# A decoder layer on eight cores: the page maximum through TensorE, the attention norm by pairs of heads

## The chip, the cores and the metric

The kernel runs on the eight cores of one Trainium2 chip, the same program on each. No core sends anything to another. The metric is the device time of the slowest core in microseconds (us); a measured time is one execution of the whole program, launch to end.

## The reference

One layer of a hybrid decoder for 512 prompt tokens and for 8 single tokens that are decoded against 4096 cached positions each (32 pages of 128).

```python
z = rmsnorm(h, g_mix) @ w_in                 # 2048 -> 5120: q, k, v, u, v_g, 1024 columns each
o = rmsnorm(attend(q, k, v, lam), g_sub) * (1 - lam_init)     # norm over the 128 values of a head
    # attend: 8 heads, two softmax maps of 64 dimensions each with an ALiBi bias;
    # (softmax(s1) - lam * softmax(s2)) @ v; the decoded token over 4096 cached rows and itself
sg = gelu(z_u) * (tril(w_s) @ rmsnorm(gelu(z_g), g_v) + b)    # per group of 128 columns
h = h + concat([o, sg]) @ w_out              # 2048 -> 2048
h = h + square(relu(rmsnorm(h, g_ffn) @ w_up)) @ w_down       # 2048 -> 8192 -> 2048
h = h + (p @ w_ple_proj) * sigmoid(rmsnorm(h, g_ple) @ w_ple_gate)
y = rmsnorm(h, g_final)
```

All is float32, and the new keys, values and gate rows are results too.

## The kernel before

Each core owns 64 prompt tokens and one decoded token (65 columns, TO), and works out the keys of all 512 prompt tokens itself. Where float32 on PE is too slow, an operand is split into a high part (written by ScalarE, ACT, as a rounded copy, `w_hi`) and the rest (VectorE, DVE, `w_lo` = whole - high), and three matmuls replace one.

The order of PE's work, which is written out by hand and is also the order of the weights' transfers:

1. Eight units for the queries and eight for the gate's `u` (`unit`, 16 matmuls of 128 x 129 each, one slab of weights of 1 MB each).
2. Eight key units (`keys(h)`, split operands). Behind each come the scores of the head before it and the transposed weights of the head before that (`turn_weights`). VectorE meanwhile splits the weights, adds the bias, and scores the cached key pages against the decoded query (`score`: a product and a reduction over a 128 x 1024 page). The pages are gathered by POOL, through a ring of six places, 32 key pages and then 32 value pages.
3. Eight units for the gate's values `v_g`.
4. Sixteen sums of inputs (`sum_inputs(ft)`, weights times inputs, four matmuls of 128 x 512), and between them the weighing of the 32 value pages (`weigh(g)`, four matmuls over a split page), by the table `weighed(ft)`, from `WEIGH_FROM` = 3 on. A page can be weighed once the softmax over the pages is there: `softmax_max` (bias and maximum over the pages, on each partition), the maximum over the 128 partitions, `softmax_shift`, the exponent on ACT, and its split into `probs_two`. VectorE moves each sum out (`sums_out`).
5. Eight value units (`unit(V0 + h)`), whose results are the attention's outputs too; VectorE moves them out (`values(h)`) and finishes the gate (`gated`).
6. The wide part: 160 slabs of 1 MB (w_out, w_up, w_down, the gate), in 320 pieces of two input tiles (`wide_piece(m)`, six matmuls of 65 x 512). Each piece is split by ACT and VectorE in a ring of three (`split_hi`, `split_lo`). The first pieces are those of w_out's gate half; the attention's half follows once its norm is done: `norm_squares`, `norm_sums`, `norm_roots`, `norm_scale` are put at pieces 3, 4, 5 and 6, and the split of the result (`mix_hi(2)`, `mix_lo(2)`) at piece 8.

A slab lies in one of eight places of SBUF. SP issues the transfers in order, each as soon as its place is free: for the wide part, when VectorE has split the two pieces of the slab that lay there (semaphore `wlo_done`); before, when PE has ended the group. Three of the places lie where the pages were.

The names of the diff's wait counts: `max_part` (the maximum per partition is there), `max_ready` (over all partitions), `shifted`, `probs_ready`, `on_sq`, `on_ss`, `on_root`, `on_step`, `attn_ready` (the steps of the attention's norm), `acc_left` (a PSUM bank is free), `s_left` (the scores' bank `ps_s` is free).

Of the kernel before, what the change touches and what calls it, by code (L numbers as in the profile page):

```python
# [18 lines left out]
F32 = mybir.dt.float32  # L19
# [8 lines left out]
P = 128  # L28
# [4 lines left out]
G = 8  # L33
# [163 lines left out]


# [4 lines left out]
WEIGH_FROM = 3  # L203


def weighed(ft):

    return min(NPG, (5 * (ft - WEIGH_FROM + 1) + 1) // 2) if ft >= WEIGH_FROM else 0
# [46 lines left out]
def build_layer(nc, t_in, t_out):  # L255
    with ExitStack() as ctx:
# [51 lines left out]
        q_all = h_early.tensor("q_all", [P, H * QK])  # L308
        sc = h_early.tensor("sc", [P, SEQ])
# [23 lines left out]
        o_sq = o_late.tensor("o_sq", [P, H, TO])  # L333
        o_rs = o_late.tensor("o_rs", [P, H, TO])
# [29 lines left out]
        mx_part = top.tensor("mx_part", [P, 2 * H])  # L364
        mx_all = top.tensor("mx_all", [P, 2 * H])
# [55 lines left out]
        k_times_q, k_used, v_used = sem("k_times_q"), sem("k_used"), sem("v_used")  # L421
        s_biased, max_part, max_ready = sem("s_biased"), sem("max_part"), sem("max_ready")
# [60 lines left out]
        def _(sp):  # L483
# [42 lines left out]
            for s in range(OUT0 + 3, SLABS):  # L526
# [12 lines left out]
                if s == max(PAGE_SLOT_ENDS) + 8:  # L539
# [4 lines left out]
                    sp.wait_ge(attn_ready, 1)  # L544
# [14 lines left out]
        def _(pool):  # L559
# [74 lines left out]
            pool.wait_ge(max_part, 1)  # L634
            pool.partition_all_reduce(mx_all[:, :], mx_part[:, :], P, RMAX).then_inc(max_ready, 1)
# [13 lines left out]
        def _(pe):  # L649
# [91 lines left out]

            def sum_inputs(ft):
# [70 lines left out]


            pe.wait_ge(wt_ready, H)
            for ft in range(KT):
                sum_inputs(ft)
                for g in range(weighed(ft - 1), weighed(ft)):
                    weigh(g)
# [9 lines left out]
                if f == SLAB_K - 1 and i == 1:  # L829

                    pe.wait_ge(gv_summed, 1)
                    pe.wait_ge(s_left, H)
# [36 lines left out]

            def norm_sums():  # L870

                pe.wait_ge(on_sq, 1)
                pe.wait_ge(self_ready, 2)
                pe.wait_ge(gate_part, 2 + G)
                for half_h, bank in ((0, ps_s), (1, ps_t)):
                    ins = pe.matmul(bank[:, 0:H // 2 * TO], ones[:, :],
                                    o_sq[:, half_h * H // 2:(half_h + 1) * H // 2, :].rearrange("p h n -> p (h n)"),
                                    start=True, stop=True)
                ins.then_inc(on_ss, 1)

# [47 lines left out]
            def turn_group(e):  # L928
# [9 lines left out]
                if e >= 2:  # L938

                    pe.wait_ge(in_lo_done, len(MIX_PARTS) + e - 1)  # L940
                else:
                    pe.wait_ge(attn_ready, 1)
# [827 lines left out]
```

## Time and profile before

| | |
|---|---|
| median of 2 runs | 878.93 us (878.45 to 879.42) |
| the profiled execution | 878.45 us, span 876.7 us on its slowest core, core 1 |
| spans of cores 0 to 7 | 869.5, 876.7, 862.8, 872.2, 874.5, 867.6, 876.1, 869.8 us |
| busy share of the span on core 1 | PE 91%, DVE 72%, ACT 53%, POOL 15% |
| bytes moved on core 1 | 257.66 MB, 294 GB/s over the span |
| chain that ended last, by engine | PE 51%, DMA 28%, DVE 10%, ACT 6%, issue 5% |

The profile is of one execution, on core 1 unless another core is named. PE is TensorE's matmuls, DVE VectorE, ACT ScalarE, POOL GpSimd and SP the engine that issues the weights' transfers; SPq is its queue. A line such as L1568 is line 1568 of the kernel. In a row `out<-in` names the tensors; xN is the number of instructions that a row merges. "idle before <-X" is the time that the engine stood ahead of the instruction, and X what released it.

### The profile page before, as it was taken

The numbers are of one execution on the slowest core, as the hardware profiler recorded it, in microseconds if no ns is written. First come the engines' busy times: TensorE is split into PE (matmuls) and PEld (weight loads), VectorE is DVE, ScalarE is ACT, GpSimd is POOL, SyncE is SP. The second block draws the span as 40 slices with busy tenths as digits, with TensorE's granted clock in tenths as the row PEclk, the third lists the DMA queues.
The fourth block names the chain that finished last, engine by engine and source line by source line (L and its number), as shares of the span: only waits on it lengthen the run. The fifth ranks groups of instructions, "written<-read, shape, count | busy, mean of one in ns | idle before, by whom it ended". The sixth has DMA issues, their size and how long they took to land.

```text
span 876.7 us, 10687 instructions; the slowest of 8 cores (862.8 to 876.7 us)
## 1 busy us (share of the span) xinstructions
PE 800.8 (91%) x4232; PEld 530.4 (61%) x4232; DVE 633.3 (72%) x698; ACT 463.7 (53%) x541; POOL 129.9 (15%) x115
## 2 busy tenths in 40 slices
PE   4889999999859999879999989999999999999894
PEld 4879999999524459645555545555555545554442
DVE  2532789879476651589888878888878778787785
ACT  2422321202144430558877767777767667676774
POOL 2414332224145500000011011101000000000000
PEclk9999999999969999989999999999999999999998
DMA  8998985579958868969999999999999999999990
GB/s 234 282 280 264 320 269 178 190 223 316 336 185 263 263 216 280 306 239 321 342 344 345 320 321 342 341 342 326 345 344 341 329 335 347 341 331 339 342 354 26
DMA packets 42933, 257.66 MB, mean 294 GB/s; under 512 B 5006, under 2 KB 7182, under 8 KB 16642
## 3 DMA queue, kind: packets, MB, share of 16 engines
q1 hardware_dynamic: 33252, 222.47, 75.9%
q0 software_dynamic: 9632, 34.52, 12.4%
q8 instruction: 33, 0.54, 0.2%
q14 instruction: 16, 0.13, 0.1%
HBM read 255.90 MB, written 1.07 MB: 293 GB/s over the span
## 4 chain that ended last, share of the span: by engine, by line
PE 51%; DMA 28%; DVE 10%; ACT 6%; issue 5%; SPq 0%; ACTq 0%; DVEq 0%; POOL 0%
PE acc L922 20%; PE acc L699 11%; DMA weight_slot<-wide 10%; PE acc L681 8%; DVE w_lo L1568 6%; DMA weight_slot_keys<-wide 5%; ACT w_hi L1135 5%; PE acc L747 5%; DMA weight_slot_sums<-wide 3%; DMA weight_slot<-w_in 3%; DMA page<-cache_k,rows 2%; PE ps_n L767 2%; PE ps_o L767 2%; DMA weight_slot_pages<-wide 2%; DMA x_chunk<-x_chunk 1%
## 5 line engine op out<-in xcount | busy, mean ns | idle before, releaser
L1568 DVE TENSOR_TENSOR w_lo<-weight_slot,w_hi 128x1024 fp32r<-128x1024 f32 x150 | 183.6, 1240 | 45.2 <-ACT w_hi L1135 43.0
L1135 ACT ACTIVATE w_hi<-weight_slot 128x1024 fp32r<-128x1024 f32 x150 | 156.5, 1058 | 61.7 <-DMA weight_slot<-wide 33.9
L922 PE MATMUL acc<-w_hi,in_hi 128*65 128x512 f32 x384 | 155.7, 405 | 20.7 <-DVE w_lo L1568 20.4
L922 PE MATMUL acc<-w_hi,in_lo 128*65 128x512 f32 x384 | 152.7, 398 | 0.0
L922 PE MATMUL acc<-w_lo,in_hi 128*65 128x512 f32 x384 | 152.2, 396 | 0.0
L922 PE MATMUL acc<-w_hi,hid_hi 128*65 128x512 f32 x256 | 103.8, 406 | 8.4 <-DVE w_lo L1568 7.9
L681 PE MATMUL acc<-x_chunk,weight_slot 128*128 128x129 f32 x704 | 86.6, 285 | 19.8 <-DMA weight_slot<-w_in 19.7
L1568 DVE TENSOR_TENSOR w_lo<-weight_slot_pages,w_hi 128x1024 fp32r<-128x1024 f32 x72 | 89.4, 1255 | 18.5 <-ACT w_hi L1135 17.7
L922 PE MATMUL acc<-w_lo,hid_hi 128*65 128x512 f32 x256 | 100.6, 393 | 0.0
L922 PE MATMUL acc<-w_hi,hid_lo 128*65 128x512 f32 x256 | 100.6, 393 | 0.0
L922 PEld LDWEIGHTS acc<-w_hi,in_hi 128*65 128x65 f32 x384 | 52.5, 137 | 77.0 <-DVE w_lo L1568 37.6
L681 PEld LDWEIGHTS acc<-x_chunk,weight_slot 128*128 128x128 f32 x704 | 84.8, 201 | 21.9 <-issue 17.5
L1135 ACT ACTIVATE w_hi<-weight_slot_pages 128x1024 fp32r<-128x1024 f32 x72 | 75.9, 1059 | 30.5 <-PE acc L922 20.8
L922 PEld LDWEIGHTS acc<-w_hi,in_lo 128*65 128x65 f32 x384 | 52.5, 137 | 37.6 <-issue 1.6
L1568 DVE TENSOR_TENSOR w_lo<-weight_slot_keys,w_hi 128x1024 fp32r<-128x1024 f32 x50 | 62.4, 1259 | 13.0 <-ACT w_hi L1135 12.5
L922 PEld LDWEIGHTS acc<-w_lo,in_hi 128*65 128x65 f32 x384 | 52.8, 138 | 26.9 <-issue 1.4
L1568 DVE TENSOR_TENSOR w_lo<-weight_slot_sums,w_hi 128x1024 fp32r<-128x1024 f32 x48 | 57.6, 1222 | 12.6 <-ACT w_hi L1135 12.6
L644 POOL TENSOR_TENSOR relu_sq<-relu 65x512 f32<-65x512 f32 x16 | 23.9, 1496 | 288.0 <-ACT relu L1205 288.0
L922 PEld LDWEIGHTS acc<-w_hi,hid_hi 128*65 128x65 f32 x256 | 34.5, 135 | 48.9 <-DVE w_lo L1568 25.8
L1135 ACT ACTIVATE w_hi<-weight_slot_keys 128x1024 fp32r<-128x1024 f32 x50 | 52.7, 1059 | 21.2 <-PE acc L922 10.6
L1135 ACT ACTIVATE w_hi<-weight_slot_sums 128x1024 fp32r<-128x1024 f32 x48 | 49.8, 1057 | 18.8 <-DMA weight_slot_sums<-wide 10.5
L699 PE MATMUL acc<-x_hi,w_hi 128*128 128x258 f32 (+1 forms) x256 | 52.4, 286 | 1.4 <-issue 1.4
(242 smaller groups left out, 1101.3 us busy)
## 6 DMA issues: line engine op xcount, KB each, us to landing
weight_slot<-wide SPq DMA_DIRECT2D x75, 1024.0 KB
weight_slot_pages<-wide SPq DMA_DIRECT2D x36, 1024.0 KB, 12.3
weight_slot<-w_in SPq DMA_DIRECT2D x33, 1024.0 KB
weight_slot_keys<-wide SPq DMA_DIRECT2D x25, 1024.0 KB
weight_slot_sums<-wide SPq DMA_DIRECT2D x24, 1024.0 KB
x_raw<-x_rest SPq DMA_DIRECT2D x4, 770.0 KB, 11.3
weight_slot_keys<-w_in SPq DMA_DIRECT2D x3, 1024.0 KB
weight_slot_sums<-w_in SPq DMA_DIRECT2D x3, 1024.0 KB
```

The costliest lines, as they stand in the source:

```text
L644: pool.tensor_tensor(relu_sq[:, j % 2, :], relu[:, j % 2, :], relu[:, j % 2, :], ALU.mult).then_inc(relu_squared, 1)
L681: ins = pe.matmul(acc[:, bank, 0:cols], w[:, k, :], moving(k), start=(k == 0), stop=(k == KT - 1))
L699: ins = pe.matmul(acc[:, bank, 0:b - a], w[:, m % W_RING, at], x[:, k, a:b], start=(k == 0 and w is w_hi and x is x_hi), stop=(k == KT - 1 ...
L747: ins = pe.matmul(acc[:, bank, :], x[:, c, ft % SLAB_K * P:(ft % SLAB_K + 1) * P], wt[:, c, :, :].rearrange("p h n -> p (h n)"), start=(c ...
L767: ins = pe.matmul(bank[0:2 * H, :], probs_two[:, g, i, :, :].rearrange("p a c -> p (a c)"), v[:, (K_PIECES + g) % W_RING, i * BANK:(i + 1) ...
L922: ins = pe.matmul(acc[0:TO, bank, :], x[:, t, :], w[:, (V_PIECES + m) % W_RING, k * BANK:(k + 1) * BANK], start=(m == FIRST_PIECE[e] and k ...
L1135: act.activation(w_hi[:, m_all % W_RING, :], slot[slot_of(s)][:, at:at + PIECE], ACT.Copy).then_inc(whi_done, 1)
L1568: dve.tensor_tensor(w_lo[:, m_all % W_RING, :], slot[slot_of(s)][:, at:at + PIECE], w_hi[:, m_all % W_RING, :].bitcast(F32), ALU.subtract) ...
```

## The change

- The maximum over the partitions: POOL's `partition_all_reduce` goes. PE transposes the per-partition maxima (`turn_max`) ahead of the first sum of inputs, VectorE reduces them to one column and multiplies a piece of the identity by it (`softmax_max_all`), and PE spreads the diagonal to all partitions by a matmul with ones behind the first sum (`spread_max`); VectorE copies the result.
- The key pages are scored sooner: three pages instead of two late in the even heads, and bias and maximum after the seventh gate unit instead of the last.
- The first three value pages are split ahead of the exponent (ACT) and ahead of the first sum moved out and the shift (VectorE); the weighing begins at tile 2 and follows another table.
- The attention's norm: the 64 prompt columns go by pairs of heads, squares, sums, roots and scale of the first pairs between the value units, of the last two at pieces 0 to 4; the decoded token's eight columns follow alone. The first three wide pieces are split between the value units.

The diff without the declarations and the old functions' bodies, which stand above:

```diff
-WEIGH_FROM = 3
+WEIGH_FROM = 2
 def weighed(ft):
-    return min(NPG, (5 * (ft - WEIGH_FROM + 1) + 1) // 2) if ft >= WEIGH_FROM else 0
+    return (16 * (ft - WEIGH_FROM + 1) + 6) // 7 if ft >= WEIGH_FROM else 0
...
@@ POOL @@
-            pool.wait_ge(max_part, 1)
-            pool.partition_all_reduce(mx_all[:, :], mx_part[:, :], P, RMAX).then_inc(max_ready, 1)
...
@@ PE @@
+            def turn_max():
+                pe.wait_ge(max_part, 1)
+                pe.wait_ge(s_left, H)
+                turn(ps_s[0:2 * H, 0:P], mx_part[:, :]).then_inc(max_turned, 1)
+            def spread_max():
+                pe.wait_ge(max_diag, 2)
+                pe.matmul(ps_s[:, P:P + 2 * H], ones[0:2 * H, :], mx_diag[:, :], start=True, stop=True
+                          ).then_inc(max_spread, 1)
...
+            turn_max()
             pe.wait_ge(wt_ready, H)
             for ft in range(KT):
                 sum_inputs(ft)
+                if ft == 0:
+                    spread_max()
                 for g in range(weighed(ft - 1), weighed(ft)):
                     weigh(g)
...
+            def pair_sums(i):
+                pe.wait_ge(on_sq, i + 1)
+                if i == 0:
+                    pe.wait_ge(self_ready, 2)
+                if i == 1:
+                    pe.wait_ge(gate_part, 2 + G)
+                if i >= 2:
+                    pe.wait_ge(on_step, 2 * (i - 2) + 2)
+                pe.matmul((ps_s, ps_t)[i % 2][:, 0:P], ones[:, :],
+                          o_sq[:, 2 * i:2 * i + 2, :].rearrange("p h n -> p (h n)"), start=True, stop=True
+                          ).then_inc(on_ss, 1)
+            def sample_sums():
+                pe.wait_ge(on_sq, NORMS)
+                pe.wait_ge(on_step, 2 * (PAIRS - 2) + 2)
+                pe.matmul(ps_s[:, 0:H], ones[:, :], o_sq_one[:, :], start=True, stop=True
+                          ).then_inc(on_ss, 1)
             for h in range(H):
                 unit(V0 + h, E_V + h, head_cols(h), 2 * TO)
+                if h >= 2 and h % 2 == 0:
+                    pair_sums(h // 2 - 1)
...
             for m in range(PIECES):
                 wide_piece(m)
+                if m == 0:
+                    pair_sums(PAIRS - 1)
                 if m == NORMS_AT:
-                    norm_sums()
+                    sample_sums()
...
@@ ACT @@
+            split_values_hi(0, W_RING)
             act.wait_ge(shifted, 1)
             act.activation(probs[:, :, :], probs[:, :, :], ACT.Exp).then_inc(probs_ready, 1)
...
-            split_values_hi(0, W_RING)
...
-            mix_hi(0)
-            mix_hi(1)
+            pair_squares(0)
             for m in range(W_RING):
                 split_hi(m)
+            pair_roots(0)
+            pair_squares(1)
+            mix_hi(0)
+            pair_roots(1)
+            pair_squares(2)
+            mix_hi(1)
+            pair_roots(2)
+            pair_squares(3)
...
                 if m == SQUARES_AT:
-                    norm_squares()
+                    pair_roots(PAIRS - 1)
+                    sample_squares()
                 if m == ROOTS_AT:
-                    norm_roots()
+                    sample_roots()
...
@@ DVE @@
+            def softmax_max_all():
+                dve.wait_ge(max_turned, 1)
+                dve.wait_ge(p_ready, H)
+                dve.tensor_reduce(mx_col[:, :], ps_s[0:2 * H, 0:P], AX.X, ALU.max).then_inc(max_diag, 1)
+                dve.wait_ge(max_diag, 1)
+                dve.tensor_scalar(mx_diag[:, :], ident[0:2 * H, 0:2 * H], mx_col[:, :], None, ALU.mult
+                                  ).then_inc(max_diag, 1)
             def softmax_shift():
+                dve.wait_ge(max_spread, 1)
+                dve.tensor_copy(mx_all[:, :], ps_s[:, P:P + 2 * H]).then_inc(max_ready, 1)
...
-                score_pages(2 if h >= 1 else 1)
+                score_pages((3 if h % 2 == 0 else 2) if h >= 1 else 1)
                 keys(h)
...
                 score_pages(2 if g < 2 else 1)
-            score_pages(NPG)
-            softmax_max()
+                if g == G - 2:
+                    score_pages(NPG)
+                    softmax_max()
+            softmax_max_all()
...
+            split_values_lo(0, W_RING)
             sums_out(0)
             softmax_shift()
...
             sums_out(1)
+            dve.wait_ge(probs_hi_done, 1)
+            dve.tensor_tensor(probs_two[:, :, :, 1, :], probs[:, :, :].rearrange("p g (i c) -> p g i c", i=2),
+                              probs_two[:, :, :, 0, :].bitcast(F32), ALU.subtract).then_inc(probs_lo_done, 1)
             sum_keys()
...
+            def norm_scale(i):
+                dve.wait_ge(on_root, i + 1)
+                if i < PAIRS:
+                    hs, cols = slice(2 * i, 2 * i + 2), slice(1, TO)
+                    rs = o_rs[:, hs, :]
+                    sums = (ps_s, ps_t)[i % 2][:, 0:P].rearrange("p (h n) -> p h n", n=OWN)
+                else:
+                    hs, cols, rs, sums = slice(0, H), 0, o_rs_one[:, :], ps_s[:, 0:H]
+                dve.reciprocal(rs, rs).then_inc(on_step, 1)
+                dve.wait_ge(on_step, 2 * i + 1)
+                dve.scalar_tensor_tensor(rs, sums, SS_OVER, rs, ALU.is_lt, ALU.mult).then_inc(on_step, 1)
+                dve.wait_ge(on_step, 2 * i + 2)
+                dve.scalar_tensor_tensor(mix[:, hs, cols], o_all[:, hs, cols], scale_g[:, :], rs, ALU.mult, ALU.mult
+                                         ).then_inc(attn_ready, 1)
+            for h in range(H):
+                gated(h)
+                if h >= 4 and h % 2 == 0:
+                    norm_scale(h // 2 - 2)
+                values(h)
+                if h == 2:
+                    for m in range(W_RING):
+                        split_lo(m)
+                if h == 4:
+                    mix_lo(0)
+            mix_lo(1)
...
+                if m == SQUARES_AT:
+                    norm_scale(PAIRS - 2)
+                if m == SQUARES_AT + 1:
+                    norm_scale(PAIRS - 1)
                 if m == SCALED_AT:
-                    norm_scale()
+                    norm_scale(PAIRS)
```

## Rows read from the trace of the kernel before

**Rows 1.** The page, GB/s in 40 slices of the span, 21.9 us each.

```profile
GB/s 234 282 280 264 320 269 178 190 223 316 336 185 263 263 216 280 306 239 321 342 344 345 320 321 342 341 342 326 345 344 341 329 335 347 341 331 339 342 354 26
```

**Rows 2.** Stretches of core 1: busy time by engine, PE's granted clock, DMA share, GB/s.

```profile
195.00:245.00 50.00, 43.20 (x289) 34.55 (x287) 30.63 (x41) 8.12 (x21) 12.45 (x11) 0.96 0.99 328
245.00:300.00 55.00, 48.96 (x157) 21.43 (x157) 39.47 (x44) 27.65 (x30) 29.12 (x22) 0.91 0.68 223
336.00:360.00 24.00, 22.24 (x198) 22.03 (x197) 4.51 (x20) 3.68 (x5) 0.00 (x0) 1.00 0.81 270
...
500.00:600.00 100.00, 94.23 (x417) 52.49 (x416) 83.00 (x73) 72.45 (x80) 12.05 (x8) 1.00 1.00 336
```

**Rows 3.** Timeline of PE, 224 to 252: start, duration, instruction.

```profile
224.42 13.90 PE L747 MATMUL acc<-wt,weight_slot_keys 128*128 128x512 f32 x32
251.04 0.59 PE L767 MATMUL ps_n<-w_hi,probs_two 128*16 128x512 f32 x1 [12.72 <-DVE w_lo L1476]
```

**Rows 4.** The chain that ended last, 205 to 262: start, duration, what.

```profile
208.69 18.22 DMA page<-cache_k,rows
...
231.20 12.67 issue
...
255.74 0.44 PE ps_t L663 x4
256.18 3.44 PE acc L747 x8
259.61 0.47 PE ps_n L767 x2
```

**Rows 5.** Timeline of VectorE, 230 to 251.

```profile
244.30 0.69 DVE L1409 TENSOR_TENSOR probs<-probs,mx_all 128x512 f32<-128x512 f32 x1 [12.37 <-POOL mx_all L635]
244.91 1.99 DVE L1482 TENSOR_REDUCE g_ss<-g_sq 128x129 f32<-128x1032 f32 x1
246.81 0.75 DVE L1468 TENSOR_SCALAR xv<-acc,gains 128x512 f32<-128x512 f32 x1
```

**Rows 6.** Timeline of PE, 368.5 to 379.3: the seventh wide piece begins.

```profile
379.01 0.69 PE L922 MATMUL acc<-w_hi,in_hi 128*65 128x512 f32 x1 [4.45 <-DVE w_lo L1568]
```

**Rows 7.** VectorE's instructions by line and form: busy us, mean ns, idle before.

```profile
L1568 DVE TENSOR_TENSOR w_lo<-weight_slot,w_hi 128x1024 fp32r<-128x1024 f32 x150 | 183.6, 1240 | 45.2 <-ACT w_hi L1135 43.0
...
L1393 DVE TENSOR_REDUCE s_raw<-page 128x16 f32<-128x1024 f32 x32 | 39.0, 1220 | 1.1
...
L1598 DVE RECIPROCAL o_rs<-o_rs 128x520 f32<-128x520 f32 x1 | 3.4, 3396 | 0.0
...
L1254 DVE RECIPROCAL rstd<-rstd 128x129 f32<-128x129 f32 x1 | 1.0, 965 | 1.7 <-ACT rstd L962 1.7
```

**Rows 8.** Timeline of SP's queue: the issues of weight slabs, 311 to 390.

```profile
311.66 5.61 SPq L501 DMA_DIRECT2D weight_slot_pages<-wide  x2
...
358.27 0.33 SPq L501 DMA_DIRECT2D weight_slot_sums<-wide  x1
...
361.27 7.66 SPq L501 DMA_DIRECT2D weight_slot_pages<-wide  x3
378.98 8.18 SPq L501 DMA_DIRECT2D weight_slot<-wide  x3
```

**Rows 9.** Timelines of VectorE and PE in one key period, 129 to 141.

```profile
133.54 1.23 DVE L1319 TENSOR_TENSOR w_lo<-weight_slot,w_hi 128x1024 fp32r<-128x1024 f32 x1 [0.21 <-ACT w_hi L990]
...
134.87 0.29 DVE L1375 TENSOR_SCALAR mix_w<-lam_sel,row_r 128x128 f32<-128x128 f32 x1
...
138.80 1.05 PE L738 MATMUL ps_t<-mix_w,pr 128*128 128x128 f32 x8
```

**Rows 10.** Timeline of ScalarE, 244 to 252.

```profile
246.22 2.94 ACT L1088 ACTIVATE w_hi<-page 128x1024 fp32r<-128x1024 f32 x3
```

**Rows 11.** Timeline of VectorE, 320 to 412: the sample's last step.

```profile
363.71 0.18 DVE L1593 TENSOR_SCALAR o_all<-o_one 128x8 f32<-128x8 f32 x1
```

**Rows 12.** What PE waited for on core 4: us in total, times, longest.

```profile
PE ps_n L767 <- DVE w_lo L1476: 9.5, 1, 9.5
```

More of the change, by code:

```diff
@@ L196 @@
 SQUARES_AT, NORMS_AT, ROOTS_AT, SCALED_AT, PARTS_AT = 3, 4, 5, 6, 8
+PAIRS = H // 2
+NORMS = PAIRS + 1
 def wide_bank(e):
     return e if e < OUTS else e % 2 * 2
-WEIGH_FROM = 3
+WEIGH_FROM = 2
 def weighed(ft):
-    return min(NPG, (5 * (ft - WEIGH_FROM + 1) + 1) // 2) if ft >= WEIGH_FROM else 0
+    return (16 * (ft - WEIGH_FROM + 1) + 6) // 7 if ft >= WEIGH_FROM else 0
 assert weighed(KT - 1) == NPG
@@ L308, in build_layer @@
         q_all = h_early.tensor("q_all", [P, H * QK])
+        mx_map = h_early.again()
         sc = h_early.tensor("sc", [P, SEQ])
@@ L332, in build_layer @@
         o_all = o_late.tensor("o_all", [P, H, TO])
-        o_sq = o_late.tensor("o_sq", [P, H, TO])
-        o_rs = o_late.tensor("o_rs", [P, H, TO])
+        o_sq = o_late.tensor("o_sq", [P, H, OWN])
+        o_rs = o_late.tensor("o_rs", [P, H, OWN])
+        o_sq_one = o_late.tensor("o_sq_one", [P, H])
+        o_rs_one = o_late.tensor("o_rs_one", [P, H])
         gains = top.tensor("gains", [P, GAINS])
@@ L868, in _ @@
                     ins.then_inc(o_turned, 1)
[L870 to L879, printed above, removed]
             def wide_piece(m):
@@ L941, in turn_group @@
                 else:
-                    pe.wait_ge(attn_ready, 1)
+                    pe.wait_ge(attn_ready, NORMS)
                 for k in range(SLAB_K):
@@ L1091, in _ @@
             split_values_hi(0, W_RING)
+            act.wait_ge(shifted, 1)
+            act.activation(probs[:, :, :], probs[:, :, :], ACT.Exp).then_inc(probs_ready, 1)
+            act.wait_ge(probs_ready, 1)
+            act.wait_ge(w_turned, H)
+            act.activation(probs_two[:, :, :, 0, :], probs[:, :, :].rearrange("p g (i c) -> p g i c", i=2), ACT.Copy
+                           ).then_inc(probs_hi_done, 1)
             for ft in range(WEIGH_FROM, KT):
@@ L1141, in mix_hi @@
                 if a == 0:
-                    act.wait_ge(attn_ready, 1)
+                    act.wait_ge(attn_ready, NORMS)
                 else:
@@ L1555, in _ @@
             dve.wait_ge(gate_part, 2 + G)
-            for g in range(G):
-                gated(g)
-                values(g)
-                if g == 5:
-                    mix_lo(0)
-            mix_lo(1)
             def split_lo(m):
@@ L1569, in split_lo @@
                                   w_hi[:, m_all % W_RING, :].bitcast(F32), ALU.subtract).then_inc(wlo_done, 1)
-            for m in range(W_RING):
-                split_lo(m)
+            def norm_scale(i):
[23 more added lines that the diff above has]
+            mix_lo(1)
             dve.wait_ge(acc_left, GROUPS)
@@ L1593, in _ @@
             dve.tensor_scalar(o_all[:, :, 0], o_one[:, :], O_MAX, -O_MAX, ALU.min, ALU.max).then_inc(seq_done, 1)
-            def norm_scale():
-                dve.wait_ge(on_root, 2)
-                dve.reciprocal(o_rs[:, :, :], o_rs[:, :, :]).then_inc(on_step, 1)
-                dve.wait_ge(on_step, 1)
-                for i, bank in enumerate((ps_s, ps_t)):
-                    hs = slice(i * H // 2, (i + 1) * H // 2)
-                    dve.scalar_tensor_tensor(o_rs[:, hs, :], bank[:, 0:H // 2 * TO].rearrange("p (h n) -> p h n", n=TO),
-                                             SS_OVER, o_rs[:, hs, :], ALU.is_lt, ALU.mult).then_inc(on_step, 1)
-                dve.wait_ge(on_step, 3)
-                dve.scalar_tensor_tensor(mix[:, 0:H, :], o_all[:, :, :], scale_g[:, :], o_rs[:, :, :], ALU.mult,
-                                         ALU.mult).then_inc(attn_ready, 1)
             def add_group(e):
```

40 lines of the change are left out of this document (19 added, 21 removed).

## Prediction

> **What bounds the kernel now.** I read the slices of the span first, then the table of stretches, and only then the engines. In the second half the core's 16 DMA engines are full: 320 to 354 GB/s in every slice from the nineteenth on but the last [rows 1], share 1.00 [rows 2]. There the 160 wide weight slabs of 1.05 MB come in, one per 3.1 us (1.05 MB by 336 GB/s), and PE needs less for one. So what comes early in the span counts for the end only by moving the moment from which this stream never pauses again. Before that moment the share is 0.68 in 245 to 300 and 0.81 in 336 to 360 [rows 2]: the eight places in SBUF are full, and PE is late in freeing them. What makes PE late? Two gaps are seen. PE runs the first four sums of inputs without a break from 224.42 to 238.3 and then stands until 251.04 [rows 3]. The chain of waits says for whom: the last key page needs 18.22 us to land, and from 231.20 on comes 12.67 us of "issue" [rows 4], which is POOL's partition reduction; the shift that waits for it starts at 244.30 [rows 5], 13.1 us after the partial maximum. The second gap is the 4.45 us ahead of the seventh wide piece, at 379.01 [rows 6]; VectorE is then in a reciprocal of 3.40 us [rows 7]. The queue of SP shows the price: the eleventh wide slab is issued at 368.6 (361.27 + 7.66 - 0.33), the twelfth only at 378.98 [rows 8].
>
> The profiled execution is this kernel's 878.45 us run, 1.75 us over its span of 876.7; the median of the two runs is 0.5 us above it. All sums below are on core 1, in its trace's time; the end is carried over to the other cores at the close.
>
> **The maximum: what goes, what comes.** The 13.1 us on POOL go. In their place come one transpose, a reduce over 16 x 128, a product with a 16 x 16 piece of the identity, a matmul and a copy of 128 x 16. The transpose costs at most the 0.44 us that four of them take [rows 4]; I take 0.35 with its wait. The small VectorE operations have no row of their size: above, 1.99 us for a reduce of eight times the length [rows 5]; below, 0.29 us for a 128 x 128 operation [rows 9]. Between 0 and 2 us each, they lie under the first sums (three at 3.47, 13.90 by 4 [rows 3]) and cost nothing; without that cover it would be their own length, some 1 us in all. A rule speaks against this move: the Trainium skill, "GPSIMD Engine Reference", section Engine selection, gives a reduction along the partitions to GPSIMD and not to VectorE. The 13.1 us above don't bear it out at this size; by it this part would gain nothing, which is a rival below.
>
> *The new wait.* PE now waits for the partial maximum ahead of all sums, so whatever makes it late holds up everything queued on PE. It must come by 226, not 231.2. For that each even head takes one page more on VectorE, three in all, each two passes over 128 x 1024 of some 1.22 us [rows 7]. Is there room? In a key period the mixing weights end at 135.16 (134.87 + 0.29) and PE asks for them at 138.80 [rows 9]: 3.6 us. VectorE has only 0.21 us to spare per period (its wait ahead of the split at 133.54 [rows 9]), so the lateness adds up: 2.4 after head 2, 4.4 after head 4, 6.3 after head 6. It passes 3.6 once, at head 5, by some 0.4 us, and is 1.2 us late for the weights of head 7. I take 1.5 us lost on PE; the bounds are 0 and all three pages, 7.3. The last key page is then asked for at about 202 instead of 208.69; with the same 18.2 us it is there at 220.5, the maximum at 224.6, while PE ends the gate units at 225.9 (224.42 + 1.5). Should it land at 226.9 as now, PE waits 5 us.
>
> *The chain after it.* Sums start at 226.3 (225.9 and the transpose). VectorE and ScalarE now split value pages 0 to 2 ahead of the shift and the exponent. ScalarE: gelu and square of the last group until 227.7, three splits of 2.94 us [rows 10], 230.7; VectorE's last split 1.24 later [rows 7], 232; one sum moved out 0.75, the copy, the shift 0.69 [rows 5]: 233.8. From the end of the shift the order is g_ss 1.99, a sum moved out 0.75 [rows 5] and the low half of the weights, of the shift's size, 0.7; the key sums are now behind it: 237.3. PE has three sums and the spread done at 236.8 (226.3 + 10.4 + 0.1). So the first page is weighed at 237.4, with a wait of 0.6 us. After three pages (each two such pairs of 0.47 [rows 4], 2.8 us), the fourth sum (3.47) and the transposes (0.44) PE is at 244.1, where it is now at 256.18 [rows 4]: 12.1 us. I take 12 (bounds 6 to 13.5). Weighing from tile 2 on adds no work; PE has no other gap there now (48.96 us busy of 55 in 245 to 300, the rest being the wait until 251.04 [rows 2, 3]), and 2.3 pages per sum instead of 2.5 ask less of the page ring. POOL, freed of the reduction, fetches value pages 6 and on from about 230, not 251.
>
> **The norm by pairs.** Removed from VectorE's path inside the wide pieces: the 3.40 us [rows 7] and three steps behind it of some 0.5 each, 5.0 us, in one piece between two splits. Two of the four pairs go beside the value units, where VectorE is busy for 4.5 of 24 us [rows 2]; a pair costs 0.96 (the 128 x 129 reciprocal [rows 7]) and twice 0.29, 1.5 us. Two pairs and the sample token (0.6) stay among the pieces, at pieces 3, 4 and 6. PE gets three small matmuls between the value units: 0.7 us with the waits, 0 at best. The splits of pieces 0 to 2 come ahead of the fourth value unit's results, when their slabs (asked for at 311.7 and 316.9 [rows 8]) are long there.
>
> I follow VectorE piece by piece in the old time. The last value unit ends at 358.3 + 0.7 [rows 8]. The sample's last small step ends at 363.9 now [rows 11], behind three splits that are moved away: 363.9 - 3.7 + 0.7 = 360.9. Then: split 3 ends 363.2 (ScalarE's half of it waits for piece 0, done at 360.8), pair 2 364.7, split 4 365.9, pair 3 367.4, split 5 368.6, split 6 369.8, sample 370.4, split 7 371.6, split 8 372.8, the low part of the mix 373.5, split 9 374.7, splits 10 and 11 377.2 (1.24 each [rows 7]). A slab's place is free after two splits, so slab 11 is issued at 368.7 as now, slab 12 at 371.7 instead of 378.98, slab 14 at 377.2 instead of 386.8 (378.98 + 8.18 - 0.33 [rows 8]). With 3.1 us per slab the stream does not pause from slab 11 on: slab 14 is in at 381.1 instead of 389.9. That is 8.8 us (bounds 4 and 11: a pair's three steps may also wait on ScalarE's roots, and slab 15 onwards may find the stream idle by the odd half microsecond).
>
> **Sum.** 878.45 - 12 - 8.8 = 857.7 on core 1. Not every core gains as much: core 4, whose span is 874.5, waits 9.5 us ahead of the first weighing where core 1 waits 12.72 [rows 3, 12], so it comes down by 8.8 + 8.8 and ends at 856.9, plus 1.75: 858.7. It becomes the slowest. With the median's 0.5: 859 us.
>
> **The rivals.** (a) The extra pages land on PE in full: 7.3 instead of 1.5, 865. For it, VectorE's slack of 0.21 us; against, the room of 3.6. (b) The norm gives nothing, since the waits between three engines (square, matmul, root, reciprocal) take the place of the reciprocal and the stream still pauses until 387: 859 + 8 = 867. For it, PE now waits for VectorE and ScalarE inside the value units; against, a value unit lasts 3.6 us and each step under 1. (c) The new path is no faster than POOL's, so that the change doesn't do what it says: 859 + 12 = 871. Against: 13 us buys five instructions of under 2. This is where the Trainium skill's rule leads. (d) Slower: the value pages. VectorE and ScalarE now stop for pages 0 to 2 ahead of the first sum moved out and of the shift, and the DMA engines are full in 195 to 245 (share 0.99 [rows 2]). Page 2 is asked for at about 209.7; the first weighing follows its landing by 8.0 us (1.0 + 1.24 + 0.75 + 0.3 + 0.69 + 3.44, and the wait of 0.6). The gains are used up when it lands at 250, 40 us after the request, against 18.2 shown for a key page; if it waits for all of that stretch's 16.4 MB, 50 us, the kernel takes 859 + 30 = 889. (e) More: the earlier requests for key pages leave the stream fuller, and PE loses no clock in either gap: 853.
>
> **How the numbers follow.** Forecast 0.60 (856 to 862), (a) 0.12, (b) 0.12, (c) 0.06, (d) 0.03, (e) 0.07. The range 851 to 868 leaves out (c), (d) and the tails of the others. About 2% is what a measurement of this kernel tells from no change; that is 861.4. Below it lie five sixths of the forecast and (e): 0.57; slower by over 2% only (d), 0.03; 0.40 between.
>
> **What would show it.** Right: no partition reduction, and PE's wait ahead of the first weighing under 2 us on every core; weighing begins near 237; no 4 us wait ahead of the seventh wide piece, no reciprocal longer than 1 us after the values; value units begin near 315; the DMA share at 1.00 from about 357 on; slabs twelve to fourteen issued 3 us apart. Wrong: key units longer than now or gaps between them; a wait of PE for the transposed maximum above 2 us (the last key page late); gaps between value units; or a stream that is as full as hoped and an end that does not move, which would mean that I took the wrong engine for the bound.

## The result, and the profile after

The changed kernel takes 0.983 of the time of the kernel before (95% interval 0.978 to 0.987), 15 us of 879. The median of its 13 runs is 867.16 us; forecast were 859 us, with a range of 851 to 868. In some executions of every kernel here (over half for some of the experiments) a pair of cores, or a die, has a granted clock of 0.96 or less and ends 8 us or more later, so that the experiments are also compared by the mean span of the cores above 0.965 (undisturbed below): 871.6 us before, 858.2 after.

The profiled execution took 864.17 us, its span on the slowest core, 7, is 862.3. The cores' spans average 857.7, where the kernel before has 871.2. The stream of wide slabs is as full as it was [rows 1]:

```profile
GB/s 236 308 285 254 317 271 173 247 204 321 335 323 262 260 195 295 302 335 341 340 331 341 319 339 335 335 343 337 339 334 341 331 340 339 337 331 339 335 277 25
```

PE around the maximum, on core 7 (start, duration, instruction; idle time before it in brackets, where there was any). Where [rows 3] had 12.72 us of waiting there are 0.43:

```profile
222.87 0.27 PE L669 MATMUL ps_s<-ident,mx_part 128*16 128x128 f32 x1
...
226.51 0.39 PE L756 MATMUL ps_s<-mx_diag,ones 16*128 16x16 f32 x2
226.83 7.13 PE L764 MATMUL acc<-wt,weight_slot_keys 128*128 128x512 f32 x16
234.40 0.40 PE L784 MATMUL ps_n<-w_hi,probs_two 128*16 128x512 f32 x1 [0.43 <-DVE probs_two L1549]
```

VectorE in the same stretch. The shift no longer waits for POOL [rows 5]. The partial maximum ends at 221.4; on the mean core (the average over the eight) that is 220.5, where it was 226.9 (core 1, on which the forecast was made, was the latest with 231.2):

```profile
220.42 1.02 DVE L1453 TENSOR_REDUCE mx_part<-probs 128x16 f32<-128x512 f32 x1
...
223.28 0.27 DVE L1460 TENSOR_REDUCE mx_col<-ps_s 16x1 f32<-16x128 f32 x1
223.58 0.22 DVE L1462 TENSOR_SCALAR mx_diag<-ident,mx_col 16x16 f32<-16x16 f32 x1
...
230.29 0.16 DVE L1467 COPY mx_all<-ps_s 128x16 f32<-128x16 f32 x1
230.49 0.69 DVE L1469 TENSOR_TENSOR probs<-probs,mx_all 128x512 f32<-128x512 f32 x1
```

The norm: PE's waits among the first wide pieces, still core 7. The 4.45 us of [rows 6] are gone; the seventh piece begins without a wait, and what is left lies ahead of the first, the fifth and the sixth:

```profile
344.36 0.45 PE L952 MATMUL acc<-w_hi,in_hi 128*65 128x512 f32 x1 [0.45 <-DVE o_all L1608]
...
351.23 0.41 PE L952 MATMUL acc<-w_hi,in_hi 128*65 128x512 f32 x1 [0.88 <-DVE w_lo L1623]
...
353.85 0.45 PE L952 MATMUL acc<-w_hi,in_hi 128*65 128x512 f32 x1 [0.94 <-DVE w_lo L1623]
```

VectorE by form: the reciprocal of 3.40 us [rows 7] has become four of 0.94.

```profile
L1635 DVE RECIPROCAL o_rs<-o_rs 128x128 f32<-128x128 f32 x4 | 3.8, 944 | 0.0
```

SP's queue: slabs 9 to 11, and 3 us behind them slabs 12 to 14, where [rows 8] has 10.4 us between slab 11 and slab 12:

```profile
347.09 7.06 SPq L509 DMA_DIRECT2D weight_slot_pages<-wide  x3
357.15 5.80 SPq L509 DMA_DIRECT2D weight_slot<-wide  x3
```

So the signs that the prediction named for "right" are there (the weighing begins at 233.4 on the mean core and the value units at 311.4, each some 4 us sooner than named), and the end still comes 5.5 us later than forecast in this execution (864.17 for 858.7), 8 in the median. Where did they go? Not into the wide pieces: there the DMA engines stay full to the end, as before. The stretch table says it. First core 1 of the kernel before (busy time by engine, PE's granted clock, DMA share, GB/s), in four stretches that the rows ahead of the prediction don't hold:

```profile
240.00:260.00 20.00, 8.96 (x27) 3.78 (x28) 13.46 (x15) 8.74 (x10) 8.13 (x6) 0.66 0.47 169
...
360.00:370.00 10.00, 9.75 (x36) 5.82 (x37) 7.32 (x15) 5.25 (x6) 0.00 (x0) 0.83 1.00 331
370.00:380.00 10.00, 3.80 (x15) 1.77 (x14) 8.24 (x7) 5.13 (x7) 0.00 (x0) 0.89 0.62 225
380.00:390.00 10.00, 10.00 (x36) 5.55 (x35) 6.83 (x8) 5.30 (x5) 0.00 (x0) 0.77 0.66 220
```

And core 7 of the changed kernel:

```profile
240.00:260.00 20.00, 20.00 (x67) 8.75 (x66) 13.05 (x13) 10.59 (x12) 10.54 (x10) 1.00 0.94 323
...
360.00:370.00 10.00, 10.00 (x44) 5.77 (x44) 8.72 (x9) 7.43 (x7) 0.00 (x0) 1.00 0.97 306
370.00:380.00 10.00, 9.71 (x46) 5.51 (x45) 9.20 (x9) 7.92 (x9) 0.00 (x0) 1.00 1.02 338
380.00:390.00 10.00, 9.62 (x46) 5.47 (x45) 8.66 (x11) 7.72 (x12) 0.00 (x0) 1.00 0.99 337
```

What matters is the share in 360 to 380 of the kernel before: 1.00 and still 0.62, although in the last ten of them PE works for 3.8 us and SP issues nothing until 378.98 [rows 8]. One minus the share, times the length, is the time for which the DMA engines stood idle: 3.8 + 3.4 = 7.2 us in 370 to 390 on this core, not 8.8, and it begins 7 us behind the gap in SP's queue (the share is 0.95 in 370 to 376).

### The profile page after: what moved, and what is told of

It is laid out like the page before. It is cut to its first block, busy times and chain, and to the rows that moved or that the text cites. A ratio compares the mean times of both kernels' runs of the same rounds, so it can differ in the third digit from the quotient of the medians.

```text
span 862.3 us, 10727 instructions; the slowest of 8 cores (849.2 to 862.3 us)
## 1 busy us (share of the span) xinstructions
PE 798.0 (93%) x4241; PEld 528.2 (61%) x4241; DVE 635.3 (74%) x712; ACT 465.3 (54%) x548; POOL 131.7 (15%) x114
## 4 chain that ended last, share of the span: by engine, by line
PE 42%; DMA 29%; DVE 17%; ACT 7%; issue 5%; SPq 0%; ACTq 0%; DVEq 0%
PE acc L952 19%; DMA weight_slot_pages<-wide 9%; PE acc L687 8%; DMA weight_slot_keys<-wide 7%; DVE w_lo L1623 7%; PE acc L764 5%; ACT w_hi L1167 5%; DMA weight_slot<-w_in 4%; DMA weight_slot<-wide 4%; PE acc L705 3%; DVE page L1440 3%; DMA page<-cache_v,rows 2%; DVE s_raw L1442 2%; DMA weight_slot_sums<-wide 2%; PE ps_n L784 2%
## 5 line engine op out<-in xcount | busy, mean ns | idle before, releaser
L952 PE MATMUL acc<-w_hi,hid_hi 128*65 128x512 f32 x256 | 104.1, 407 | 10.2 <-DVE w_lo L1623 9.7
L687 PEld LDWEIGHTS acc<-x_chunk,weight_slot 128*128 128x128 f32 x704 | 84.1, 199 | 20.5 <-issue 18.3
L1112 ACT ACTIVATE w_hi<-page 128x1024 fp32r<-128x1024 f32 x32 | 32.4, 1051 | 41.2 <-PE ps_o L784 35.7
## 6 DMA issues: line engine op xcount, KB each, us to landing
weight_slot_sums<-w_in SPq DMA_DIRECT2D x3, 1024.0 KB, 10.2
```

Source lines behind the costliest of these rows:

```text
L687: ins = pe.matmul(acc[:, bank, 0:cols], w[:, k, :], moving(k), start=(k == 0), stop=(k == KT - 1))
L952: ins = pe.matmul(acc[0:TO, bank, :], x[:, t, :], w[:, (V_PIECES + m) % W_RING, k * BANK:(k + 1) * BANK], start=(m == FIRST_PIECE[e] and k ...
L1112: act.activation(w_hi[:, (K_PIECES + g) % W_RING, :], page[:, n % RING, :], ACT.Copy).then_inc(whi_done, 1)
```

## The experiments

**The theory.** The end is set by the stream of slabs, and a step gains the time for which it keeps the DMA engines from standing idle; what PE or SP gains beyond that is lost again. Worked out from the stretch tables of each profile, as the mean over its undisturbed cores, the idle time between 200 and 800 us is ("changed" is here the profile of e0_after, the same kernel run again; the profile shown above has 20.5 and a mean span of 857.7):

```
us idle in        200-240  240-260  260-320  320-360  360-390  390-800   sum   mean span
before                0.8      8.1     13.8      6.0      5.9      1.1  35.6       871.1
maximum only          0.2      0.9     16.0      3.7      5.0      0.5  26.3       861.5
norm only             1.1      7.2     14.8      6.7     -0.3      0.2  29.8       867.0
changed               0.2      1.6     16.9      3.7     -0.2      0.0  22.2       856.2
slab sooner           0.4      1.3     16.5      2.1     -0.1      0.8  20.9       857.5
POOL's maximum        0.2      1.4     16.6      4.2     -0.2      0.6  22.8       858.7
sum thrice            0.2      1.1     21.4      6.2      0.1      0.9  29.9       867.0
7 us at piece 60      0.3      1.0     15.5      3.6     -0.2      2.5  22.6       862.3
late pages            0.6      7.2     17.4      8.6     -0.3      0.3  33.7       867.7
early pages           0.7      1.5     12.5      4.1      3.5      0.8  23.2       861.4
fetch behind          0.2      2.3     16.0      5.2      4.8      2.8  31.2       856.2
```

The shares are rounded to 0.01, which makes up to 0.8 us in the last column and a tenth or two elsewhere, and the two profiles of the changed kernel differ by 1.7 in the sum and by 1.5, the other way, in the span; so a difference of 2 means nothing. The idle time saved follows the difference of the table below within 2.5 us in all rows but two: "7 us at piece 60" has 0.4 more than the changed kernel and ends 3.6 later, and "fetch behind" is only 4.4 below the kernel before, where its end comes 8.6 sooner. That run was made on another chip, on which the kernel before itself has a mean span of 865.5 instead of 871 to 872.5, and no profile of it was taken there; whether the count holds for it is not shown.

The times of all runs (ratio to the kernel before on the same chip with its interval; mean span of the undisturbed cores, and its difference to theirs in the kernel before; single cores scatter by 4 us, so that a difference holds to some 1.5; the intervals of e1, e2, e4, d2 and m3 reach 1, so that what is said of these five rests on the mean span alone):

```
run               ratio   95% interval       mean span   difference
e1_max_only       0.996   0.991 to 1.001         862.8         -8.7
e2_norm_only      0.997   0.994 to 1.000         866.9         -4.7
e0_after          0.982   0.975 to 0.988         858.2        -13.4
v1_slab_sooner    0.981   0.974 to 0.988         856.4        -15.2
e3_pool_max       0.984   0.971 to 0.998         859.0        -11.8
e4_late_pages     0.997   0.988 to 1.006         868.4         -2.5
d1_sum_thrice     0.986   0.975 to 0.997         864.8         -6.0
d2_idle_wide      0.988   0.973 to 1.003         861.0         -9.8
m1_early_pages    0.980   0.968 to 0.991         862.4        -10.1
h1_before_half    0.969   0.957 to 0.981         850.0        -22.5
h2_after_half     0.944   0.936 to 0.953         831.5        -41.0
m3_fetch_behind   1.002   0.995 to 1.008         856.9         -8.6
```

**The two halves.** e1_max_only is the changed kernel with the norm of the kernel before; e2_norm_only is the kernel before with the new norm.

The norm's lines on PE in e1, against the changed kernel; in e2, against the kernel before, the same the other way round:

```diff
-                if h >= 2 and h % 2 == 0:
-                    pair_sums(h // 2 - 1)
...
+            def norm_sums():
...
+                    norm_sums()
```

> The maximum and the order of the pages as in the changed kernel, the attention's norm as in the kernel before. Theory A (the end is set by the transfer stream, and each part gives the time for which it keeps the DMA engines from standing idle; the norm part was overrated at 8.8 us): 9 to 11 us faster than before, and PE's wait ahead of the seventh wide piece back at 3 to 4.5 us. Rival B (the norm by pairs gives nothing at the end, as the slabs it lets SP issue sooner only queue): as fast as the changed kernel, 14 to 15 us faster than before. Rival C (the two parts are worth the 12 and 8.8 us forecast, and something else in the changed kernel takes 6 us): 12 us faster.

> The attention's norm by pairs as in the changed kernel, the maximum on POOL and the order of the pages as before. Theory A: 3 to 6 us faster than before, with slabs 12 to 14 issued some 9 us sooner against the start of the value units, and the DMA engines idle for 5 to 7 us less in the 30 us behind the value units. Rival B: 0 to 1 us. Rival C: 8.8 us faster.

> The changed kernel itself, again, beside its two halves: 14 to 16 us faster than before by every theory; the theories differ in how the halves share it (A: the halves add up to it, 10 and 4; B: 14 and 0; C: the halves add up to 21 and the whole is 6 less).

The maximum alone gives 8.7 us, the norm alone 4.7, together 13.4: the halves add up, and the theory holds, if a little below its numbers for e1 and the whole. B and C fall: the norm gives something, and nothing is lost where the two meet. In e1 PE waits as it did, on core 1:

```profile
363.74 0.45 PE L936 MATMUL acc<-w_hi,in_hi 128*65 128x512 f32 x1 [4.43 <-DVE w_lo L1594]
```

In e2 core 1 has no pause left where the kernel before stood at 0.62 and 0.66:

```profile
360.00:370.00 10.00, 8.04 (x34) 4.25 (x33) 9.38 (x16) 6.05 (x8) 0.00 (x0) 1.00 1.02 334
370.00:380.00 10.00, 10.00 (x45) 5.65 (x44) 8.92 (x8) 7.61 (x8) 0.00 (x0) 1.00 1.00 325
380.00:390.00 10.00, 9.71 (x46) 5.45 (x45) 9.09 (x9) 7.77 (x8) 0.00 (x0) 1.00 1.01 324
```

That whole pause was 5.9 us on the mean core. It is gone, and 4.7 us come out at the end.

**Is it the stream that sets the end?** Two kernels put some 7 us of PE into the changed kernel, at two places. First d1, then d2:

```diff
-                for c in range(SEQ // P):
+                for c in [c for _ in range(3 if ft == KT - 1 else 1) for c in range(SEQ // P)]:
...
+                if m == 60:
+                    for _ in range(9):
+                        pe.matmul(acc[:, 1, 0:7 * TO], ones[:, :], mix[:, 0:7, :].rearrange("p k n -> p (k n)"),
+                                  start=True, stop=True)
                 wide_piece(m)
```

> The changed kernel with the last of the sums of inputs done three times over, 6.9 us more on PE ahead of the value units, while the places are full and the DMA engines idle. Theory A: each of these us adds idle time to the DMA engines and moves the end: 6 to 7 us later than the changed kernel. Rival (the stream has slack there): 0 to 2 us.

> The changed kernel with nine matmuls more, some 7 us of PE, ahead of wide piece 60, where the DMA engines are full: they write sums that nobody reads. Theory A: PE has finished sooner than the stream delivers, eight places are in flight, and the end does not move, 0 to 1 us. Rival (PE or the chain through its pieces sets the end): 6 to 7 us later, as in the run with the sum done three times.

d1 ends 7.4 us later than the changed kernel, and its DMA engines stand idle for 7.7 us more: as expected, or a little above. d2 does not do what I expected: 3.6 us later, between the two cases. Its matmuls last from 435.3 to 442.4 on core 0, and the DMA engines are idle for 2.5 us more in 390 to 800, though not over the whole of 200 to 800. About half of the delay is caught up: PE has a lead on the stream there, but one of less than these 7 us.

The next pair takes the stream away instead.

```diff
-                sp.dma_start(slot[slot_of(s)][:, :], slab_source(s)).then_inc(slab_in[slot_of(s)], 16)
+                w = KT * P // 2 if s >= OUT0 + 16 else KT * P
+                sp.dma_start(slot[slot_of(s)][:, 0:w], slab_source(s)[:, 0:w]).then_inc(slab_in[slot_of(s)], 16)
```

> The kernel before, with only the first half of the columns of each wide slab loaded from the seventeenth on: the other half keeps what the place held, so the output is not the reference's, and the stream of wide slabs is halved while every engine does the same work. It is the base for the run of the changed kernel with the same cut. Theory A: PE has a wait for the stream in each wide piece now, and without it this kernel ends 10 us or more sooner than the kernel before.

> The changed kernel with the same cut (half of each wide slab from the seventeenth on is not loaded, the output is not the reference's). Theory A (the forecast's 20.8 us were gained on PE, and the stream, not PE, sets the end): without the stream's limit the changed kernel is 17 to 21 us faster than the kernel before with the same cut, where with the full stream it is 13. Rival (PE loses the 6 to 7 us somewhere in the wide pieces): 13 us here too.

With half the bytes the kernel before ends 22.5 us sooner and the changed one is another 18.5 us faster than that: what was forecast was there on PE (17.6 on core 4, 20.8 on core 1), and the stream takes 5 us of it. Core 1 of h2 in 500 to 600; PE is at 98% and the DMA engines at 0.57, where in [rows 2] they are at 94% and 1.00:

```profile
500.00:600.00 100.00, 98.33 (x439) 55.84 (x439) 85.81 (x77) 76.62 (x82) 10.53 (x7) 1.00 0.57 175
```

**What of the maximum part gives the 8.7 us?** The change puts a new path in POOL's place and has the key pages scored sooner. e3 undoes the first, e4 the second (their lines in this order).

```diff
+            pool.wait_ge(max_part, 1)
+            pool.partition_all_reduce(mx_all[:, :], mx_part[:, :], P, RMAX).then_inc(max_ready, 1)
...
-            turn_max()
...
-                    spread_max()
...
-            softmax_max_all()
...
-                score_pages((3 if h % 2 == 0 else 2) if h >= 1 else 1)
+                score_pages(2 if h >= 1 else 1)
...
-                if g == G - 2:
-                    score_pages(NPG)
-                    softmax_max()
+            score_pages(NPG)
+            softmax_max()
```

> The changed kernel with POOL's partition reduction back in place of the transpose, reduce, diagonal, spread and copy; the order of the key pages, the early splits of the value pages and the weighing from tile 2 on stay. Theory A (a step counts by the time for which it leaves the DMA engines idle): POOL has the maximum some 13 us after the partial one at 220, so near 234, and the shift and the weights follow; PE waits 5 to 6 us ahead of the first weighing, POOL asks for its value pages later by 12, and the end moves by 2 to 5 us over the changed kernel. Rival (the reduction's 13 us were what counted): 8 us or more later. Rival (the order did it all): under 1 us.

> The changed kernel with the scoring of the key pages in the order of the kernel before: two pages for each head but the first, the last pages and the partial maximum behind the last gate unit. The new path of PE and VectorE stays, so that PE asks for the partial maximum ahead of all sums and waits. Theory A: the partial maximum comes 5 to 7 us later than at 220, PE waits for it 3 to 5 us with its queue behind it, and the end moves by 2 to 4 us over the changed kernel. Rival (the early pages matter for nothing): under 1 us. Rival (they cost VectorE and PE in the key units): 1 us faster.

Both miss, in opposite directions. With POOL's reduction back the kernel is only 1.6 us slower, which is hardly more than the scatter; with the pages late it is 10.9 us slower, all of the maximum part and more. On core 6 of e4 PE waits 4.55 us for the partial maximum, runs the eight matmuls behind it in 5.22 us instead of 3.60 (the granted clock is 0.70 in 229 to 234.5), and waits again for the weights:

```profile
228.91 0.38 PE L669 MATMUL ps_s<-ident,mx_part 128*16 128x128 f32 x1 [4.55 <-DVE mx_part L1453]
229.08 5.22 PE L764 MATMUL acc<-wt,weight_slot_keys 128*128 128x512 f32 x8
...
234.56 7.13 PE L764 MATMUL acc<-wt,weight_slot_keys 128*128 128x512 f32 x16
243.87 0.40 PE L784 MATMUL ps_n<-w_hi,probs_two 128*16 128x512 f32 x1 [2.18 <-DVE probs_two L1548]
```

So the new path, which stands ahead of all sums, needs the early pages. Are they enough without it? m1 is the kernel before with these lines and nothing else of the change:

```diff
-                score_pages(2 if h >= 1 else 1)
+                score_pages((3 if h % 2 == 0 else 2) if h >= 1 else 1)
...
-            score_pages(NPG)
-            softmax_max()
+                if g == G - 2:
+                    score_pages(NPG)
+                    softmax_max()
```

> The kernel before with one thing moved: the key pages scored sooner (three behind each even head, the last ones and the partial maximum ahead of the last two gate units). POOL's partition reduction, the order behind it, the weighing from tile 3 on and the norm stay as before. Theory A' (what the maximum part gains comes from the earlier partial maximum, behind which even POOL's 13 us lie beside three sums of inputs; the new path of transpose, diagonal and spread adds next to nothing): 6 to 9 us faster than before, most of the 8.7 us by which the cores of the maximum part alone ended sooner. Rival (the path and the order behind it are needed for it): 0 to 3 us.

They are: 10.1 us, against 8.7 for the whole maximum part. With the pages early, the new path, the early splits and the weighing from tile 2 add nothing that can be measured. Why does POOL cost so little here? POOL and VectorE on core 5 of m1: the partial maximum ends at 219.06, and POOL's result is there 6.7 us later instead of 13.

```profile
213.24 0.93 POOL L590 DMA_INDIRECT page<-cache_v,rows  x1 [0.72 <-DVE s_raw L1393]
225.33 0.39 POOL L635 PARTITION_ALL_REDUCE mx_all<-mx_part  x1 [11.15 <-issue]
...
218.04 1.02 DVE L1404 TENSOR_REDUCE mx_part<-probs 128x16 f32<-128x512 f32 x1
...
225.75 0.69 DVE L1409 TENSOR_TENSOR probs<-probs,mx_all 128x512 f32<-128x512 f32 x1 [0.87 <-POOL mx_all L635]
```

And POOL on core 1 of the kernel before:

```profile
229.69 1.26 POOL L590 DMA_INDIRECT page<-cache_v,rows  x1 [3.35 <-DVE s_raw L1393]
243.87 0.39 POOL L635 PARTITION_ALL_REDUCE mx_all<-mx_part  x1 [12.92 <-issue]
```

The reduction is a row of 0.39 us. The rest is a lead-in, and in both kernels it begins where POOL's last page fetch ends: before the partial maximum in m1, and 0.25 us before it in the kernel before, where both seem one thing. The last run moves that fetch and nothing else.

```diff
-            for g in range(RING):
+            for g in range(RING - 2):
                 fetch(t_in["cache_v"], NPG + g, g)
 
             pool.wait_ge(max_part, 1)
             pool.partition_all_reduce(mx_all[:, :], mx_part[:, :], P, RMAX).then_inc(max_ready, 1)
-            for g in range(RING, NPG):
+            for g in range(RING - 2, NPG):
```

> The kernel before with one thing moved: the last two of the six value pages that POOL fetches ahead of its partition reduction are fetched behind it. The order of the key pages, VectorE's order, the weighing and the norm stay as before, and the partial maximum comes when it came. Theory L (POOL's 9 to 13 us are a lead-in that starts when its last page fetch ends, whether or not the partial maximum is there; the reduction itself is the row of 0.39 us): the last fetch ahead of it ends 8 us sooner, the reduction follows the partial maximum by 0 to 4 us instead of 9 to 13, and the kernel is 6 to 9 us faster than before, like the run with the key pages scored sooner. Rival (the reduction takes 13 us from the partial maximum on): no gain, 0 to 1 us slower, as two value pages come later.

Theory L holds: 8.6 us by the mean span, the whole maximum part, by two numbers. The reduction starts 0.1 to 4.6 us behind the partial maximum on the undisturbed cores, as that theory has it. The early pages are thus not needed either: what gains is that the maximum over the partitions is there sooner, by whichever way. VectorE's order is as it was; on core 7 the partial maximum ends at 223.48, and the reduction starts 4.6 us behind it, 12.32 us behind the last fetch:

```profile
214.84 0.93 POOL L590 DMA_INDIRECT page<-cache_v,rows  x1 [2.32 <-DVE s_raw L1393]
228.09 0.39 POOL L635 PARTITION_ALL_REDUCE mx_all<-mx_part  x1 [12.32 <-issue]
...
222.47 1.01 DVE L1404 TENSOR_REDUCE mx_part<-probs 128x16 f32<-128x512 f32 x1
...
228.51 0.69 DVE L1409 TENSOR_TENSOR probs<-probs,mx_all 128x512 f32<-128x512 f32 x1 [4.29 <-POOL mx_all L635]
```

**Another order of places.** The changed kernel, with the fifth wide slab put where a place comes free sooner.

```diff
-    held = list(order)
+    held = order[:4] + order[:1] + order[4:]
```

> The changed kernel with another order of places: the place that the splits of wide pieces 0 and 1 free ahead of the last value unit goes to the fifth wide slab in turn instead of a later one. Theory A (only transfers that start sooner count): the DMA engines, idle for a few us of the stretch between the value units and slab 11, have work there, 2 to 3 us faster than the changed kernel. A rival by which PE or VectorE sets the end there: no difference (under 1 us).

1.8 us faster than the changed kernel by the mean span, just under what was expected, and hardly more than the scatter; the idle time in 320 to 360 is 2.1, against 3.7 and 3.1 in the two profiles of the changed kernel. That it is faster is not shown. Of the pause that is left, 15 to 17 us lie in 260 to 320, where SP waits for PE to free places.

## Why the prediction was right and wrong

**The bound** was named rightly: what counts is the moment from which the stream never pauses again. d1, the halved streams and the idle times show it, with the two rows left over that are named above.

**The step that failed** is the term for the norm: "With 3.1 us per slab the stream does not pause from slab 11 on: slab 14 is in at 381.1 instead of 389.9. That is 8.8 us". It measured 4.7. The issues came as forecast: from the first value unit to the issue of slab 14 it was 59.1 us on the mean core and is 50.2, 8.8 less. But the step put a slab's landing 3.1 us behind its issue, as though the engines had been waiting for it. They were working off what was queued. The view by tile says so for slabs 9 to 11 of core 1 in the kernel before:

```profile
L501 SPq DMA_DIRECT2D weight_slot_pages<-wide x3: 327/339/340, 361.3 to 368.6; - x3
...
DMA to landing us min/median/max: 9.1/10.1/11.5
```

Slab 11, asked for at 368.6, is in at 377.7 at the earliest and not at 371.7, so the engines had work for most of the 10 us in which SP issued nothing. What could be gained was the pause that really was there, 5.9 us, and not the gap in SP's queue. The next slabs show where the rest went: slabs 17 to 19 are issued 8.9 us sooner behind the first value unit (67.6 before, 58.7 in the changed kernel and in e2, mean of the cores), but the median from issue to landing grows from 8.4 us to 13.4. The Trainium skill, "Perfetto Trace Analysis", section "DMA Instruction — HWDGE (DVE, Sync)", warns that a DMA's row ends before its data have moved, so that one that looks short may still be waiting; the 0.33 us of the issue [rows 8] beside 9.1 to landing are such a case.

**The maximum** gave 8.7. The forecast had 12 on core 1 and 8.8 on core 4; by the same rule, 12 less what a core's wait falls short of core 1's 12.72, the mean core (waits of 7.1 to 12.7, 10.2 on average) has 9.5. Its steps on PE came true: the sums begin 1.5 us later (mean of the cores 220.65 before, 222.16 after; 221.20 in e0), the extra pages cost no more, PE waits 0 to 0.9 us ahead of the first weighing, and that begins 11.3 us sooner on the mean core (244.7 and 233.4). Of those 11.3 the stream keeps 8.7: in 240 to 260 the engines were idle for 8.1 us, not for all of PE's wait, and in 260 to 320 they are now idle for 2 to 3 us more.

Nearly right by its size, that term was wrong by its cause, so that the size is in part luck. "The 13.1 us on POOL go" is not what the gain needs: with POOL's reduction kept and the pages scored sooner, or two fetches moved behind it, the gain is the same within the scatter. The prediction read the chain's 12.67 us of "issue" [rows 4] as the reduction; it is the lead-in, which starts where POOL's last fetch ends, and the reduction is a row of 0.39 us. So rival (c) had its condition met, since the new path is no faster than POOL's once the maximum is early, and its price missed, since the earlier pages gain without it.

The rest: the extra pages (a) and late value pages (d) did not come. (b), by which the norm gives nothing, was as far from the 4.7 as the forecast; that the median fell on its 867 is chance. PE lost no clock in either gap, as (e) has it (1.00, where core 1 had 0.66 and 0.77 to 0.89), and the 853 did not come. On the mean core the forecast's two terms make 9.5 + 8.8 = 18.3, and 8.7 + 4.7 = 13.4 was measured; nearly all of the difference is the norm. A smaller part of the miss lies in the base: 859 starts from core 4 (874.5 + 1.75 + 0.5 = 876.75), as though a core's lateness were its own, where the slowest of the eight stood at 879. In the profile after, cores 1 and 4 end at 849.2 and 854.4, sooner than the 857.7 and 856.9 forecast for them, and core 7 is the slowest with 862.3. 879 - 13.4 makes 865.6, close to the 867 found.

**What stays open:** why 260 to 320 is idle for longer now, what POOL does in the lead-in, and why d2 and m3 stand off the count of idle time. That the new norm goes with m1 or m3 as well as with the new path was not tried; by the sum of the halves it should give what the changed kernel gives.

## What to carry to other kernels

Where a full stream sets the end, price a step at most by the idle time of the DMA engines in its stretch, one minus the share times the length, and not by the gap of the engine that waits nor by the gap in the issuing queue: what is queued is worked off in the meantime. Ask of each long wait which instruction's end it starts from; here a wait of 13 us for a reduction started from the end of a page fetch, and two numbers in a loop were worth as much, by the mean span, as a new path over PE and VectorE.

## What the runs showed of the hardware

POOL's partition reduction of 128x16 is a row of 0.39 us in before, e2, m1 and m3 (0.39 to 1.41 in e3), with 8.5 to 13.9 us of idle time ahead of it on the cores of all five. That time is counted from the end of POOL's last indirect fetch, and it is about the same whether the operand comes early in it (m1, e3: 8.6 to 13.0) or late (m3: 9.5 to 13.9). The Trainium skill, "GPSIMD Engine Reference", section "Instruction dispatch", tells of a load of some 6 us at the first call of a freshly loaded routine, with no instruction in the profile; the missing row agrees, the length is 1.4 to 2.3 times as much, and whether it is that load no run here shows. The five rows of the new path add up to 0.27 + 0.27 + 0.22 + 0.39 + 0.16 = 1.3 us, against 0.39 for POOL's row and 8.5 or more ahead of it. The same page of the Trainium skill, section "Engine selection", gives a reduction along the partitions to GPSIMD; in these runs that costs nothing where other work covers the lead-in (m1, m3), and some 9 us where none does (before).

Four reciprocals of 128x128 take 0.94 us each; by the column that is 7.3 ns, where a reduce of 128x1024 takes 1.2.
